# Relaying the input projections, modulation weights and rotary table so that each partition of a load reads one contiguous run

### Which function is being tuned?

```python
for i in range(DEPTH):                                  # DEPTH = 4, D_MODEL = 1024
    sh_l, sc_l, gt_l = adaln(cond_lat, ada_w[i], ada_b[i])   # silu(cond) @ ada_w + b, ada_w (1024, 3072)
    sh_c, sc_c, gt_c = adaln(cond_ctx, ada_w[i], ada_b[i])
    h_lat = x * (1 + sc_l) + sh_l
    h_ctx = ctx * (1 + sc_c) + sh_c
    if i % 2 == 0:   # p = h @ gla_w_in (1024, 3072); q,k,v,g = split(p); rope on q,k of the latents
        y_lat, y_ctx = gla_layer(h_lat, h_ctx, gla_w_in[j], ..., w_out[i], rope, need_ctx)
    else:            # q,k,v,g = split(h @ na_w_in (1024, 4096)); softmax over a window of 8x16 and the context
        y_lat, y_ctx = na_layer(h_lat, h_ctx, na_w_in[j], na_rpb[j], w_out[i], need_ctx)
    x = layer_norm(ALPHA * x + gt_l * y_lat, ln_g[i], ln_b[i])
    if need_ctx:
        ctx = layer_norm(ALPHA * ctx + gt_c * y_ctx, ln_g[i], ln_b[i])
```

### What was edited?

Five kinds of loads get a source that numpy has laid out in the order of the destination: the 96 blocks of `ada_w` (512 KB), the 16 of GLA's q and k and the 64 of NA (512 KB read, 256 KB written as bf16), the 16 of GLA's v and gate (1 MB read, 512 KB written), and the 32 pieces of the rotary table (512 KB). A partition's part of a load is then one run of 4 KB (8 KB for v and gate) instead of 8 runs of 512 or 1024 bytes, or 2 of 2 KB for the table. For that GLA's q and k get separate halves of their buffer `Wqk` (before, their columns were interleaved in it row by row), and the input `gla_w_in` is split in two. The number and bytes of the loads, their queues, order, waits and buffers stay, and so does every instruction of the other engines.

```diff
-    return cst, rope
+    return cst, rope.reshape(128, 2, LAT // 512, 512).transpose(2, 0, 1, 3).reshape(LAT // 512, 128, 1024)
+
+
+def by_columns(w, n):
+
+    L, rows, cols = w.shape
+    return w.reshape(L, rows // 128, 128, cols // n, n).transpose(0, 3, 2, 1, 4).reshape(L, cols // n, 128, rows // 128 * n)
...
-    ada_w = din("ada_w", [DEPTH, D, 3 * D])
+    ada_w = din("ada_w", [DEPTH, 24, 128, KC * 128])
...
-    Wqk = carve(BF16, KC, 256)
+    Wqk = carve(BF16, 2, KC, 128)
...
-                    ins = e.matmul(pb[:, 0:n], lhsT=Wqk[:, k, j * 128:(j + 1) * 128], rhs=hT[:, k, a:a + n], start=k == 0, stop=k == KC - 1)
+                    ins = e.matmul(pb[:, 0:n], lhsT=Wqk[:, j, k, :], rhs=hT[:, k, a:a + n], start=k == 0, stop=k == KC - 1)
...
-            e.dma_start(out=ada_buf(g), in_=ada_w[0, :, g * 128:(g + 1) * 128].rearrange("(k p) c -> p k c", p=128)).then_inc(*d_ada[ada_slot(g)](g, by=16))
+            e.dma_start(out=ada_buf(g), in_=ada_w[0, g]).then_inc(*d_ada[ada_slot(g)](g, by=16))
...
-            e.dma_start(out=Wqk[:, :, w * 128:(w + 1) * 128],
-                        in_=gla_w_in[l // 2][:, w * 512 + h * 128:w * 512 + (h + 1) * 128].rearrange("(k p) c -> p k c", p=128)).then_inc(*d_wqk[w](l, h, by=16))
+            e.dma_start(out=Wqk[:, w, :, :], in_=gla_wqk[l // 2, w * GLA_H + h]).then_inc(*d_wqk[w](l, h, by=16))
...
-            e.dma_start(out=Wv[:, :, :], in_=gla_w_in[l // 2][:, 1024 + h * 256:1024 + (h + 1) * 256].rearrange("(k p) c -> p k c", p=128)).then_inc(*d_wv(l, h, by=16))
+            e.dma_start(out=Wv[:, :, :], in_=gla_wvg[l // 2, h]).then_inc(*d_wv(l, h, by=16))
...
-            e.dma_start(out=Wp(i, p), in_=na_w_in[l // 2][:, c:c + 128].rearrange("(k p) c -> p k c", p=128)).then_inc(*d_wp[i][p % 2](l, p, by=16))
+            e.dma_start(out=Wp(i, p), in_=na_w_in[l // 2, (0, 1, 3, 2)[i] * NP + p]).then_inc(*d_wp[i][p % 2](l, p, by=16))
...
-                    e.dma_start(out=ropeb[:, :, :], in_=rope_d[:, :, a:a + 512]).then_inc(*d_rope(l, s, by=16))
+                    e.dma_start(out=ropeb[:, :, :], in_=rope_d[a // 512]).then_inc(*d_rope(l, s, by=16))
```

More of the change, by code:

```diff
@@ L125, in build @@
     w_out = din("w_out", [DEPTH, D, D])
-    gla_w_in = din("gla_w_in", [2, D, 3 * D])
+    gla_wqk = din("gla_wqk", [2, 2 * GLA_H, 128, KC * 128])
+    gla_wvg = din("gla_wvg", [2, 2 * GLA_H, 128, KC * 256])
     gla_w1 = din("gla_dec_w1", [2, 2, D, 16])
@@ L130, in build @@
     gla_ng = din("gla_norm_g", [2, GLA_DV])
-    na_w_in = din("na_w_in", [2, D, 4 * D])
+    na_w_in = din("na_w_in", [2, 4 * NP, 128, KC * 128])
     natab = din("natab", [2, NA_H, 128, NBC])
@@ L134, in build @@
     cst_d = din("cst", [128, 898])
-    rope_d = din("rope", [128, 2, LAT])
+    rope_d = din("rope", [LAT // 512, 128, 2 * 512])
     out = nc.dram_tensor("out", [LAT, D], F32, kind="ExternalOutput").ap()
@@ L1376, in gla_qk @@
         def gla_qk(l, h, w):
-            e.dma_start(out=Wqk[:, :, w * 128:(w + 1) * 128],
-                        in_=gla_w_in[l // 2][:, w * 512 + h * 128:w * 512 + (h + 1) * 128].rearrange("(k p) c -> p k c", p=128)).then_inc(*d_wqk[w](l, h, by=16))
+            e.dma_start(out=Wqk[:, w, :, :], in_=gla_wqk[l // 2, w * GLA_H + h]).then_inc(*d_wqk[w](l, h, by=16))
         def gla_v(l, h):
-            e.dma_start(out=Wv[:, :, :], in_=gla_w_in[l // 2][:, 1024 + h * 256:1024 + (h + 1) * 256].rearrange("(k p) c -> p k c", p=128)).then_inc(*d_wv(l, h, by=16))
+            e.dma_start(out=Wv[:, :, :], in_=gla_wvg[l // 2, h]).then_inc(*d_wv(l, h, by=16))
         def gla_g(l, h):
-            e.dma_start(out=Wg[:, :, :], in_=gla_w_in[l // 2][:, 2048 + h * 256:2048 + (h + 1) * 256].rearrange("(k p) c -> p k c", p=128)).then_inc(*d_wg(l, h, by=16))
+            e.dma_start(out=Wg[:, :, :], in_=gla_wvg[l // 2, GLA_H + h]).then_inc(*d_wg(l, h, by=16))
         def gla_first_weights(l):
@@ L1476, in na_weights @@
         def na_weights(l, i, p):
-            c = (0, 1, 3, 2)[i] * D + p * 128
-            e.dma_start(out=Wp(i, p), in_=na_w_in[l // 2][:, c:c + 128].rearrange("(k p) c -> p k c", p=128)).then_inc(*d_wp[i][p % 2](l, p, by=16))
+            e.dma_start(out=Wp(i, p), in_=na_w_in[l // 2, (0, 1, 3, 2)[i] * NP + p]).then_inc(*d_wp[i][p % 2](l, p, by=16))
         def product(l, p, g):
@@ L1532, in ada @@
                 sp.wait_ge(p_row, g - 2)
-                e.dma_start(out=ada_buf(g), in_=ada_w[l, :, j * 128:(j + 1) * 128].rearrange("(k p) c -> p k c", p=128)).then_inc(*d_ada[ada_slot(g)](g, by=16))
+                e.dma_start(out=ada_buf(g), in_=ada_w[l, j]).then_inc(*d_ada[ada_slot(g)](g, by=16))
         def gla(l):
@@ L1708, in prep_inputs @@
     lncol = f(np.stack([np.asarray(ln_g), np.asarray(ln_b)], 1).reshape(DEPTH, 2, KC, 128).transpose(3, 0, 1, 2))
-    shared = dict(ada_w=f(ada_w), ada_b=f(ada_b), adab=adab, lncol=lncol, ln_g=f(ln_g), ln_b=f(ln_b), w_out=f(w_out), gla_w_in=f(gla_w_in),
+    gw = np.asarray(gla_w_in)
+    shared = dict(ada_w=f(by_columns(np.asarray(ada_w), 128)), ada_b=f(ada_b), adab=adab, lncol=lncol, ln_g=f(ln_g), ln_b=f(ln_b), w_out=f(w_out), gla_wqk=f(by_columns(gw[:, :, :D], 128)),
                   gla_dec_w1=f(gla_dec_w1), gla_dec_w2=f(gla_dec_w2), gla_dec_b=f(gla_dec_b),
-                  gla_norm_g=f(gla_norm_g), na_w_in=f(na_w_in), natab=natab, cst=cst, rope=rope)
+                  gla_wvg=f(by_columns(gw[:, :, D:], 256)), gla_norm_g=f(gla_norm_g), na_w_in=f(by_columns(np.asarray(na_w_in), 128)), natab=natab, cst=cst, rope=rope)
     maps = []
```

### Where does the old version spend its time?

One profiled execution on the slowest core, in us unless ns is written; L12 is line 12 of the kernel. 1 busy time (PEld: TensorE's weight loads), 2 busy tenths in 40 slices (PEclk: granted clock), 3 DMA queues, 4 the chain that ended last, 5 costly groups with the idle time before them and its releaser, 6 DMA issues.

```text
span 2853.4 us, 61269 instructions; the slowest of 8 cores (2824.1 to 2853.4 us)
## 1 busy us (share of the span) xinstructions
PE 2089.0 (73%) x19397; PEld 1445.3 (51%) x19536; DVE 1646.3 (58%) x3620; ACT 1468.9 (51%) x3202; POOL 1061.4 (37%) x963
## 2 busy tenths in 40 slices
PE   3767778757787887776776687776677788788674
PEld 2545556534455555554444465565345555555431
DVE  0445655659565555555595455565694566566567
ACT  0545556634455565555444465565344556566542
POOL 0235655657311110111385355556572111111139
PEclk9978988889898998987798888888898899898777
DMA  9644554465699989988844445545547989999854
GB/s 252 126 95 77 104 90 101 88 121 168 140 150 138 163 141 152 147 131 124 150 171 130 93 87 107 87 90 102 130 157 146 152 137 137 133 140 140 128 136 169
DMA packets 807354, 373.11 MB, mean 131 GB/s; under 512 B 645056, under 2 KB 760064, under 8 KB 807040
## 3 DMA queue, kind: packets, MB, share of 16 engines
q1 hardware_dynamic: 689424, 326.96, 55.1%
q0 software_dynamic: 108864, 37.96, 12.8%
q10 hardware_dynamic: 8752, 4.29, 0.6%
HBM read 219.32 MB, written 36.70 MB: 90 GB/s over the span
## 4 chain that ended last, share of the span: by engine, by line
PE 33%; DMA 18%; DVE 17%; issue 13%; ACT 6%; POOL 5%; SPq 4%; ACTq 1%; DVEq 1%; POOLq 0%
DMA arena<-arena 12%; PE psum L660 7%; PE psum L652 5%; PE psum L564 4%; PE psum L571 3%; DMA xt<-xt 3%; PE psum L735 3%; DVE t L1225 3%; PE psum L720 2%; DVE xt L1265 2%; DVE bst L1268 2%; DVE t L1230 2%; POOL xt L1346 2%; ACT arena L954 2%; PE psum L762 2%
## 5 line engine op out<-in xcount | busy, mean ns | idle before, releaser
L954 ACT ACTIVATE arena<-t,nm 128x832 bf16<-128x832 f32 (+1 forms) x544 | 512.7, 943 | 429.4 <-DVE nm L1225 176.1
L1225 DVE CUSTOM_DVE_ANT_0 t<-psum,arena 128x832 f32<-128x832 f32 x416 | 391.8, 975 | 181.9 <-PE psum L720 159.9
L1490 POOL TENSOR_TENSOR arena<-arena 128x512 bf16<-128x512 f32 (+1 forms) x72 | 86.6, 1203 | 1048.8 <-DVE arena L1201 1040.5
L735 PE MATMUL psum<-arena 128*128 128x64 bf16 (+1 forms) x3520 | 231.9, 203 | 172.9 <-DMA arena<-arena 171.4
L571 PE MATMUL psum<-arena,hT 128*128 128x256 bf16 x2304 | 308.6, 297 | 32.3 <-DVE lnb L1088 23.8
L735 PEld LDWEIGHTS psum<-arena 128*128 128x128 bf16 (+1 forms) x3520 | 181.2, 102 | 259.6 <-issue 207.1
L660 PE MATMUL psum<-arena,hT 128*128 128x128 bf16 x4480 | 305.6, 232 | 0.0
L762 PE MATMUL psum<-arena,UT 128*128 128x512 bf16 x1090 | 261.6, 396 | 55.8 <-DMA UT<-arena 28.2
L660 PEld LDWEIGHTS psum<-arena,hT 128*128 128x128 bf16 x4480 | 281.4, 105 | 15.9 <-issue 6.7
L652 PE MATMUL psum<-hT,arena 128*128 128x512 bf16 (+1 forms) x1139 | 277.3, 392 | 10.9 <-issue 9.1
L571 PEld LDWEIGHTS psum<-arena,hT 128*128 128x128 bf16 x2304 | 238.4, 105 | 88.3 <-issue 40.6
(11 more groups left out here) (133 smaller groups left out, 3706.9 us busy)
## 6 DMA issues: line engine op xcount, KB each, us to landing
adaW<-ada_w SPq DMA_DIRECT2D x81, 512.0 KB, 4.6
xs<-arena SPq DMA_DIRECT2D x54, 512.0 KB, 2.9
arena<-natab SPq DMA_DIRECT2D x32, 640.0 KB, 7.4
xt<-xs SPq DMA_DIRECT2D x35, 512.0 KB, 4.2
lnb<-rope SPq DMA_DIRECT2D x32, 512.0 KB, 5.5
xt<-xt SPq DMA_DIRECT2D x128, 128.0 KB, 4.3
arena<-na_w_in POOLq DMA_DIRECT2D x64, 256.0 KB, 8.8
arena<-arena SPq DMA_TRANSPOSE x624, 4.0
```

Source lines behind the costliest of these rows:

```text
L735: ins = e.matmul(ps[6][:, o:o + 64], lhsT=PT[0:m, 3 * hp + (n - 1) % 3, c * 128:(c + 1) * 128], rhs=V[p % 2][0:m, v, hp * 64:hp * 64 + 64] ...
L954: e.activation(out=E[:, 2 * hp + (n + 1) % 2, 0:cols], in_=Sx[:, hp, 0:cols], func=AF.Exp, scale=-1.0, bias=nm[:, (n + 1) % T, hp:hp + 1], ...
L1225: e.tensor_tensor_reduce(out=Sx[:, hp, c0:c0 + m], in0=S[hp][:, c0:c0 + m], in1=tab[:, 2 * (p % 2) + hp, tc:tc + m], scale=-1.0, scalar=3. ...
```

### What were the times without the change?

| | us |
|---|---|
| median of 3 runs | 2858.32 (2845.43 to 2880.98) |
| profiled execution | 2854.94 |
| its span on the slowest core (core 2) | 2853.4 |
| spans of the eight cores | 2824.1 to 2853.4 |
| busy: PE, DVE, ACT, POOL | 2089.0, 1646.3, 1468.9, 1061.4 |
| DMA queues of SP, POOL, ACT, share of 16 engines | 55.1%, 12.8%, 0.6% |
| mean granted TensorE clock, core 2 | 0.859 |

### What did the forecast say?

It took loads to bound by stage: DMA rate in the start, queueing in NA, delay of single loads in GLA. Gains of 27 + 25 + 33 = 85 us gave 2773 us, with 8 in 10 between 2720 and 2835.

### Faster or slower?

Change in run time: -2.8%.

The changed kernel is faster by 2.8%: median 2772.92 us (2764.36 to 2782.17) beside 2862.24 for the kernel before in the same runs, ratio 0.9721 with a 95% interval from 0.9687 to 0.9754, or 80 us, between 70 and 90. The profiled execution of the changed kernel took 2777.22 us, 77.7 less than before, with a span of 2775.7 on core 6. The prediction said a median of 2773 us, 85 less in the profiled execution.

The account below looks back on a forecast made before the run.

Parts of the forecast that it names:

- runs of 512 bytes already have full rate: Rival for all stages: only loads with cast gain, 3 + 16 + 26 = 45 us, to 2813; chance 5%.
- The weights' term: GLA: q and k loads on the chain give 12 us, v and gate loads 4 us.
- The copies' term: GLA: `xt<-xt` lands sooner behind shorter block and table loads in SP's queue, on half of 32 steps: 10 us.
- The burst: NA: three weight loads coming together, twelve times, each 1.5 us shorter including 0.4 for the clock: 18 us.
- The fourth load: NA: a pair's remaining weight load, beside the bias tables, gains 0.7 us, 12 times: 8 us.
- the middle between the bounds: NA, three loads together: 1.1 us gained, between 2.1 by engine time and 0.1 by `w_out`'s cost per load.
- The 0.4 us for the clock: NA: a shorter stall shortens the lower granted clock behind three loads together; 0.4 us each time, an estimate.
- No term is bought with new work: Whole kernel: issues, waits and matmuls stay; `Wqk`'s layout only changes PE's weight address, so no cost is subtracted.
- Only the start: Rival: NA loads cost what `w_out`'s do, PE is late next in GLA; 27 + 10 = 37 us, 2821; chance 20%.
- Slower, by long packets: Rival: long packets delay NA's transposes, 9.1 instead of 5.6 us for three loads, and SP's queue; 62 slower, 2920; chance 4%.
- All engine time back: Rival: NA at its far bound, start and GLA too, 33 + 45 + 75 = 153 us, 2705; chance 10%.
- Loads still cut in short runs: Rival for all relaid loads: no effect, 2858; chance 1%.

Follow-up runs that it names:

- after: The changed kernel, with all five kinds of loads relaid, against the kernel before: 2772.9 us, ratio 0.9721.
- again: The changed kernel measured once more, as partner of later runs on one chip: 2769.4 us, ratio 0.9745 to the kernel before.
- one_queue: Kernel before, short runs kept, with all sixteen first blocks of `ada_w` in SP's queue ahead of the tokens: 2838.6 us, ratio 0.9960.
- gla_only: Kernel before with only GLA's weights (q, k, v, gate) relaid: 2829.7 us, ratio 0.9932.
- ada_only: Kernel before with only the 96 blocks of `ada_w` relaid: 2819.9 us, ratio 0.9886.
- rope_only: Kernel before with only the rotary table relaid, its runs doubled from 2 to 4 KB: 2845.2 us, ratio 0.9996.
- spread4: Changed kernel with all four NA weight loads of a pair spread over its first four groups of tiles: 2724.1 us, ratio 0.9567 to the kernel before.
- na_only: Kernel before with only the 64 loads of NA's weights relaid: 2820.4 us, ratio 0.9884.
- na_2k: Changed kernel with NA's weights read in two runs of 2 KB per partition instead of one of 4 KB: 2771.3 us, ratio 0.9744 to the kernel before.
- no_rope: Changed kernel with the rotary table as it was before: 2771.1 us, ratio 0.9732 to the kernel before.

### Why was the prediction right, and where it was not?

The median was as forecast, but not because each term was, and that it came within 1 us is luck. Set against the means of the kernels that leave a stage alone, the whole change (mean of after and again) gave:

| term | predicted | measured |
|---|---|---|
| start | 27 | 94.4 - 71.3 = 23.1 |
| GLA, two layers | 25 | 15.4 + 17.2 = 32.6 |
| NA, two layers | 33 | 14.7 + 15.0 = 29.7 |
| last output projection and end | 0 | 104.6 - 108.9 = -4.3 |
| sum | 85 | 81.1 |

Errors of 4, 8, 3 and 4 us of both signs leave 4; that they cancel is luck too.

**The start.** The rate was right: 326 GB/s against 337. No run reads short runs that lie next to each other in memory, so whether their length or their place sets the rate is open. The stage end, 70 predicted and 69.7 read, was right by two errors that cancel: the last block was to land at 29.5 and landed at 36.84, and the transposes were to wait for token tiles and did not. In the chain PE and ACT follow each other from 40.29 to 69.72 without a DMA, 29.4 us, as long as before. The issues are shorter as well: issuing one block took ACT up to 8.7 us before and takes at most 0.95 now, so PE takes up the first blocks near 10 us instead of 38; the last block still decides when the transposes begin. The queues of the changed kernel, 0 to 9 us, then 9 to 30 us, columns as in the earlier trace rows:

```profile
DMA packets 910, 1.82 MB, mean 202 GB/s; under 512 B 472, under 2 KB 472, under 8 KB 910
...
q1 hardware_dynamic: 461, 1.63, 57.8%
q10 hardware_dynamic: 449, 0.19, 10.7%
...
q1 hardware_dynamic: 931, 3.42, 52.4%
q10 hardware_dynamic: 936, 3.41, 46.6%
```

From 9 us on the two queues share equally, as predicted. In the first 9 us they share by packets again: ACT's queue has its small constants ahead of its blocks (nearly all of its 449 packets are among the 472 under 512 bytes), and while they pass, SP's moves 1.63 MB. ACT's eight blocks, 4.19 MB, then need 4.19 / 3.41 x 21 = 25.8 us from about 9, which is 34.8; they land at 36.84. The prediction had found the turns by packets in the earlier trace rows and did not apply them to the constants. In the first 4 us of those rows (52 to 56 us of the kernel before) the turns stand out more clearly than in all 13:

```profile
q1 hardware_dynamic: 308, 1.13, 82.8%
q10 hardware_dynamic: 306, 0.16, 18.5%
```

That the constants are the cause of the late last block is read from the rows; no run moved them.

The rival by which runs of 512 bytes already have full rate, worth 3 us in the start, is out: 242 and 326 GB/s at equal busy shares, and one_queue's 238. The Trainium skill (DMA: Bandwidth & Descriptors, section Specifications) gives 512 B as the least transfer for line rate; these rows disagree with it for loads into SBUF on eight cores.

**GLA.** The weights' term held: 12 + 4 predicted, 16 measured by gla_only. The copies' term of 10, from blocks and table in SP's queue ahead of them, showed as 3 in ada_only and 2 in rope_only, both within the scatter. The parts alone make 21 us, the whole 32.6. The chain of the changed kernel by line, 69.7 to 573 us and 1469 to 1959 us, beside the earlier trace rows:

```profile
by line: issue 17.5%; PE psum L571 11.7%; DMA xt<-xt 8.1%; PE psum L578 7.2%; SPq L1577 5.3%; POOL xt L1353 4.9%; DMA arena<-gla_wqk 3.6%; POOL arena L1435 3.0%; DMA arena<-arena 2.8%; PE psum L591 2.8%; SPq L1585 2.6%; DVE lnb L1095 2.0%; 
...
by line: issue 17.6%; PE psum L571 12.6%; PE psum L578 10.1%; DMA xt<-xt 5.3%; POOL xt L1353 4.5%; PE psum L591 4.2%; POOL arena L1435 4.1%; DMA arena<-gla_wqk 3.1%; SPq L1577 2.8%; DMA arena<-arena 2.6%; DVE xt L1170 2.1%; PE psum L625 2.1
```

On this core the weights hold 3.6% of 503 and 3.1% of 490 us, 33.3 instead of 40.8, and the copies 66.8 instead of 86.6. Taken on all eight cores, with the medians of the two layers added, the weights go from 40.6 to 28.1, the 12 that were forecast, and the copies from 99.6 to 60.1 (66.7 in again), 33 to 40 less where 10 were forecast. Not all that leaves the chain is time won, as other waits take its place, but the term that was too small is the copies'. In gla_only, where block and table are as before, the copies already fall to 72.3, as if load beside them counted like load ahead of them. That reading is not tested, and with 3 to 6 us of scatter in each stage the surplus of the whole over the parts itself is only likely.

**NA.** The sum came near, 29.7 for 33, by pieces that missed in opposite directions. The burst was to give 1.5 us each time, and the two tiles of it went from 13.3 to 12.6 in layer 1 and from 11.0 to 9.4 (tiles 0 and 15) in layer 3, 0.7 and 1.6: 14 instead of 18 over twelve bursts. The fourth load was to give 0.7, and its tile fell by 1.5 and 0.6: 13 instead of 8. ACT's waits in four bursts of the changed kernel (1025 to 1045, 1181 to 1201, 2377 to 2397, 2516 to 2536 us), columns as in the earlier trace rows, were to be about 4.5 and are 4.3 in the mean:

```profile
ACT arena L961 <- DMA arena<-arena: 5.2, 2, 5.1
...
ACT arena L961 <- DMA arena<-arena: 6.0, 2, 5.8
...
ACT arena L961 <- DMA arena<-arena: 2.4, 1, 2.4
...
ACT arena L961 <- DMA arena<-arena: 3.6, 1, 3.6
```

The cause named for the middle between the bounds was half right: in layer 1 the longer packets do hold the first tile (+1.3), but the second is freed (-2.0), and at 2 KB the sum is nearly the same. The 0.4 us for the clock can't be told from these runs. Windows around a burst of the changed kernel, beside the earlier trace rows:

```profile
1182.00:1192.00 10.00, 2.85 (x40) 2.41 (x39) 2.55 (x11) 3.17 (x10) 0.66 (x2) 0.70 0.91 135
1192.00:1202.00 10.00, 7.59 (x67) 5.84 (x66) 6.04 (x25) 4.97 (x10) 1.41 (x2) 0.50 0.47 57
```

PE stands idle a little less, 2.85 of 10 us busy instead of 2.03, and in this burst the granted clock still falls to 0.50 (1.2 GHz) for the next 10. Over the whole of NA 1 the granted clock, as the mean of the eight cores, is 0.867 where it was 0.856. In spread4 it was 0.65 and then 0.84 behind the pair, with 5.19 of 10 us busy, and 0.889 over the layer. The blocks of `ada_w`, 6 forecast, gave 10 alone; with na_only's 30 that is 40, of which 30 are left in the whole. Why is open.

The queue of POOL, 780 to 1255 us, has its longer packets, columns as in the earlier trace rows:

```profile
q0 software_dynamic: 3456, 6.29, 9.4%
```

That is 9.4% of 475 / 24 = 1.86 us for a load instead of 2.90, near `w_out`'s 1.79 as assumed.

**"No term is bought with new work."** This step failed. The last output projection with the end is 4.3 us longer, where no load of the change remains; the last section shows the place.

**The rivals.** Only the start: out, GLA and NA gave 62 us. Slower, by long packets: the first tile of a burst does take longer, 7.0 instead of 5.7, but the four bursts read cost ACT 2.4 to 6.0 us, not 9.9. All engine time back: NA gave 30 of 75, GLA 33 of 45. Loads still cut in short runs: POOL's queue passed 22848 packets instead of 108864, about the fifth that was named.

### What carries over to other kernels?

Where two queues share DMA engines, read packets and not bytes. Here a queue of short packets beside one of long ones passed 306 packets with 0.16 MB while the other passed 308 with 1.13 MB, so lay out by numpy first the loads that others' packets overtake. The burst that held up the transposes here was cured by spreading its loads over the time in which their buffers are free, which gave as much as relaying did, and more when added to it (ratio 0.9745 to 0.9567 with all four loads spread). Sum the terms with signs, test each part alone, and read a wait on all cores: the slowest core alone showed a loss that the eight did not. A total that fits says little for its terms.

### What was not expected of the hardware?

POOL's last instruction, a DRAIN, got longer as POOL's loads got fewer packets. Rows of the last line on POOL and SP (min/median/max in ns, start), of the kernel before, then of the changed one:

```profile
L1687 POOLq DRAIN x1: 3761/3761/3761, 2848.1 to 2848.1; - x1
...
L1687 SPq DRAIN x1: 7/7/7, 2853.2 to 2853.2; - x1
```

```profile
L1692 POOLq DRAIN x1: 9396/9396/9396, 2766.1 to 2766.1; - x1
...
L1692 SPq DRAIN x1: 7/7/7, 2771.2 to 2771.2; - x1
```

Before, it ended at 2851.9, ahead of SP at 2853.2, and cost nothing. Now it ends at 2775.5, 4.3 us behind SP, and is the end of the span. It goes with the packets of POOL's queue over the span: 108864 (before) and 80192 (gla_only) 3.76 us, 51520 (na_only) 6.70, 31040 (na_2k) 7.84, 22848 (after, no_rope, spread4) 9.40, the same on every core. Why fewer packets make it longer is not settled, and it was not tried.
